# Redistributing side work over the tiles of an expert mixer: dense product, sample lookup, projection chain

### What does this kernel compute?

```python
def one(xt):                                  # a block of 128 tokens; t = 1024 prompt + 32 sample tokens
    q = (xt @ w_query).reshape(blk, PEER_HEADS, 2, D_KEY // 2)
    s = jnp.einsum('thcd,cnd->thcn', q, sub_keys).astype(jnp.float32)
    s1, i1 = lax.top_k(s[:, :, 0], PEER_TOPK)
    s2, i2 = lax.top_k(s[:, :, 1], PEER_TOPK)
    cand = (s1[..., :, None] + s2[..., None, :]).reshape(blk, PEER_HEADS, PEER_TOPK * PEER_TOPK)
    ...
    sc, pos = lax.top_k(cand, PEER_TOPK)
    idx = jnp.take_along_axis(cidx, pos, axis=-1)
    g = jax.nn.softmax(sc, axis=-1)
    u = expert_u[idx]
    act = jax.nn.gelu(jnp.einsum('thkd,td->thk', u, xt).astype(jnp.float32), approximate=False)
    vv = expert_v[idx]
    return jnp.einsum('thk,thkd->td', (g * act).astype(vv.dtype), vv)
```

### What does the change do?

The dense product makes two matmuls instead of three in a step that has a score matmul (even steps 2 to 64 of a tile), and three in the others. The sample tokens' lookup (`few_tensor`, `few_vector`, `few_scalar`) moves from tile 0 to the fifth tile (k = 4), behind that tile's lookup for the next. A round of the projection chain takes 12 steps instead of 14: on each engine two pauses are one step shorter. The load of tile 1's token rows into `m` moves from behind the chain into its last round.

```diff
--- before.py
+++ after.py
@@ -1957,6 +1957,10 @@
             for a in range(1, LAST):
                 k = ORDER[a - 1]
                 rows_k = slice((k - 1) * P, k * P)
+                if a == LAST - 1:
+                    sp.wait_ge(m_turned, LAST - 1)
+                    sp.wait_ge(m_parked, 16 * (FULL - 1))
+                    sp.dma_start(m[:], t["park_m"][0:P, :]).then_inc(m_in, 16)
                 sp.wait_ge(h1_ready, 2 * (a + 1))
                 sp.dma_start(t["park_h"][rows_k, :], h1[:]).then_inc(h_parked, 16)
                 sp.wait_ge(m_ready, a + 1)
@@ -1990,7 +1994,7 @@
                     pe.wait_ge(mix_in[(a + 1) % 2], 16 * (a // 2 + 1))
                     pe.wait_ge(h1_ready, 2 * a)
                     turn(pe, mix_of(a)).then_inc(turned, 1)
-                yield from pause(3)
+                yield from pause(2)
                 if a > 1:
                     if a < LAST:
                         pe.wait_ge(xT_a, a + 1)
@@ -2035,14 +2039,14 @@
         def ahead_vector(dve):
             yield from pause(4)
             for a in range(1, LAST + 1):
-                yield from pause(2)
+                yield
                 if a > 1:
                     norm_vector(dve, a - 1)
                 yield
                 if a < LAST:
                     dve.wait_ge(turned, a + 1)
                     dve.tensor_copy(aT[:, 4:8, :].rearrange("p k q -> p (k q)"), pt[1][:]).then_inc(xT_v, 1)
-                yield from pause(3)
+                yield from pause(2)
                 if a > 1:
                     take_turned(dve, a)
                     dve.tensor_copy(mT[:, 4:8, :].rearrange("p k q -> p (k q)"), pt[1][:]).then_inc(mT_v, 1)
@@ -2063,8 +2067,9 @@
 
         def score_tensor(pe, k, burst, every):
             pe.wait_ge(ranked, PAIRS * k)
+            if k == FULL + 2:
+                pe.wait_ge(few_ranked, 1)
             if k == 1:
-                pe.wait_ge(few_ranked, 1)
                 pe.wait_ge(mT_a, 1 + ORDER.index(1) + 1)
                 pe.wait_ge(mT_v, 1 + ORDER.index(1) + 1)
             elif k < FULL:
@@ -2096,7 +2101,7 @@
             else:
                 yield from pause(2)
                 yield from score_tensor(pe, k, 1, 2)
-            yield from pause(4 if k == 1 else 50)
+            yield from pause(4 if k == 1 else 50 if k < FULL else 26)
             if k < FULL:
                 pe.wait_ge(ranked, PAIRS * (k + 1))
                 pe.wait_ge(m_in, 16 * k)
@@ -2104,7 +2109,7 @@
             yield
 
         def look_scalar(act, k):
-            yield from pause(58 if k == 1 else 84)
+            yield from pause(49 if k == 1 else 84)
             act.wait_ge(ranked, PAIRS * (k + 1))
             act.wait_ge(negated, k)
             for h in range(PH):
@@ -2142,9 +2147,22 @@
 
 
 
+        def dense_burst(step):
+
+            scoring = 2 <= step % SLOTS <= 2 * GRP * KT and step % 2 == 0
+            return BURST - 1 if scoring else BURST
+
+        DENSE_UP_TO = [0]
+        while DENSE_UP_TO[-1] < BLOCKS * KT:
+            DENSE_UP_TO.append(DENSE_UP_TO[-1] + dense_burst(len(DENSE_UP_TO) - 1))
+
+        def dense_step(done):
+
+            return next(step for step in range(len(DENSE_UP_TO) - 1) if DENSE_UP_TO[step + 1] >= done)
+
         def dense_tensor(pe):
 
-            done = 0
+            done, step = 0, 0
             for b in range(BLOCKS):
                 pe.wait_ge(block_in[b % 3], 16 * (b // 3 + 1))
                 if b == 0:
@@ -2159,14 +2177,15 @@
                     if c == KT - 1:
                         mm.then_inc(h_dots, 1)
                     done += 1
-                    if done % BURST == 0:
+                    if done == DENSE_UP_TO[step + 1]:
+                        step += 1
                         yield
 
         def dense_scalar(act):
 
             step, lag = 0, 2
             for b in range(BLOCKS):
-                at = (KT * (b + 1) - 1) // BURST + lag
+                at = dense_step(KT * (b + 1)) + lag
                 yield from pause(at - step)
                 step = at
                 act.wait_ge(h_dots, b + 1)
@@ -2200,11 +2219,8 @@
 
         def rows_load(sp, k):
 
-            if k == 1:
-                sp.wait_ge(m_turned, LAST)
-            elif k < FULL:
+            if 1 < k < FULL:
                 sp.wait_ge(copied, FIRST_ROW[k])
-            if k < FULL:
                 sp.wait_ge(m_parked, 16 * (FULL - 1))
                 sp.dma_start(m[:], t["park_m"][(k - 1) * P:k * P, :]).then_inc(m_in, 16)
             sp.wait_ge(h_parked, 16 * (LAST - 1))
@@ -2327,7 +2343,7 @@
                                      op1=ALU.mult).then_inc(few_m, 1)
 
         def few_tensor(pe):
-            pe.wait_ge(ranked, 1)
+            pe.wait_ge(ranked, PAIRS * (FULL + 2))
             for c in range(KT):
                 for q in range(GRP):
                     mm = pe.matmul(pk[0][quarter(q)].rearrange("p j n -> p (j n)"), few_T[:, c, :],
@@ -2338,22 +2354,22 @@
                 yield
 
         def few_vector(dve, v):
+            yield from pause(12)
             dve.wait_ge(few_scored, 1)
             for step, _ in enumerate(search(dve, 0, v, pk[0], few_ranked, 1, 0)):
-                if step == 6:
-                    first_divide(dve, v, PAIRS - 1)
                 if step not in (3, 8):
                     yield
             v.settle()
             dve.tensor_copy(idx_few[:], idx_f[:, 0:QUADS]).then_inc(few_idx, 1)
             dve.tensor_scalar(neg[:, 0:2], best[:, 0:2, 0], -1.0, None, ALU.mult).then_inc(few_negated, 1)
-            yield from pause(5)
+            yield from pause(3)
             dve.wait_ge(few_grown, 2)
             v.step(dve.reciprocal(total[:, 0:2], total[:, 0:2]))
             flat = gate_few[:].rearrange("p (h k) -> p h k", h=2)
             dve.tensor_tensor(flat, flat, wide(total[:, 0:2], [P, 2, TOPK]), ALU.mult).then_inc(few_gates, 1)
 
         def few_scalar(act):
+            yield
             act.wait_ge(few_ranked, 1)
             act.wait_ge(few_negated, 1)
             flat = gate_few[:].rearrange("p (h k) -> p h k", h=2)
@@ -2409,7 +2425,9 @@
                     if step not in (3, 8):
                         yield
                 yield from first_found(dve, v, n)
-            yield from few_vector(dve, v)
+            yield from pause(4)
+            first_divide(dve, v, PAIRS - 1)
+            yield from pause(4)
 
         def rest_scalar(act):
             yield from pause(12)
@@ -2418,7 +2436,6 @@
                 yield from pause(6)
                 yield from first_gates(act, n)
                 yield from pause(3)
-            few_scalar(act)
 
 
 
@@ -2814,7 +2831,9 @@
         def beside(k, look, few, end, dense):
 
             if k == 0:
-                return [look(1), few] if few is not None else [look(1)]
+                return [look(1)]
+            if k == FULL:
+                return [after(look(k + 1), few)]
             return [look(k + 1) if k + 1 < LAST else end(k)] + ([dense] if k < FULL else [])
 
         with nc.Block() as block:
@@ -2844,7 +2863,7 @@
                 sp.dma_start(mT4.rearrange("p c q -> p (c q)"), t["park_mT"]).then_inc(mT_in, 16)
                 for b in range(3):
                     block_load(sp, b)
-                starts = {(k - 1) * SLOTS * BURST // KT: k for k in range(1, FULL)}
+                starts = {DENSE_UP_TO[(k - 1) * SLOTS] // KT: k for k in range(1, FULL)}
                 for b in range(BLOCKS):
                     if b in starts:
                         stored_out(sp, starts[b])
@@ -2929,7 +2948,7 @@
                     elif k == LAST - 1:
                         sides = [scale_gate(act), ends(end_scalar, act, k)]
                     else:
-                        sides = beside(k, lambda n: look_scalar(act, n), None, lambda n: ends(end_scalar, act, n), dense)
+                        sides = beside(k, lambda n: look_scalar(act, n), few_scalar(act), lambda n: ends(end_scalar, act, n), dense)
                     end = FIRST_PAIR[k + 1]
                     if k < LAST:
                         act.wait_ge(gates_out, GRP * GRP * k)
@@ -2997,7 +3016,7 @@
                     if k == 0:
                         sides = [ahead_vector(dve), after(rest, look_vector(dve, 1, v))]
                     else:
-                        sides = beside(k, lambda n: look_vector(dve, n, v), None, lambda n: ends(end_vector, dve, n), iter(()))
+                        sides = beside(k, lambda n: look_vector(dve, n, v), few_vector(dve, v), lambda n: ends(end_vector, dve, n), iter(()))
                     n = TILE_CALLS[k]
                     if k == FULL:
                         dve.wait_ge(consts, 16)
```

### What does the profiler show before the change?

The page is one execution under the profiler, slowest core; times in us unless marked ns, Lnnn a source line. Parts: engine busy times, 40 slices in busy tenths (PEclk is TensorE's granted clock), DMA queues, the critical chain, the costliest instruction groups (busy, mean ns, idle before and its releaser), DMA issues. The chain is left out here.

```text
span 3452.5 us, 35720 instructions
## 1 busy us (share of the span) xinstructions
PE 2869.3 (83%) x11604; PEld 1082.2 (31%) x11604; DVE 1708.3 (49%) x4812; ACT 876.0 (25%) x2510; POOL 1193.7 (35%) x1243
## 2 busy tenths in 40 slices
PE   8999967869667569999999999999656676757985
PEld 3455533436222213333333333333101010102322
DVE  5335345535878735554355544456547263632235
ACT  2222215423342422224222242222410000012214
POOL 0000013311333333333332333333356576755552
PEclk9999978989878779999999999999768595957996
DMA  3499738954999999999999999999999999999997
GB/s 106 121 334 341 231 122 329 364 216 178 372 362 384 374 390 386 371 393 422 401 379 372 383 422 398 381 373 379 413 420 418 418 416 414 407 413 357 418 368 321
DMA packets 294500, 1214.07 MB, mean 352 GB/s; under 512 B 33893, under 2 KB 73530, under 8 KB 224338
## 3 DMA queue, kind: packets, MB, share of 16 engines
q0 software_dynamic: 165008, 917.14, 66.5%
q1 hardware_dynamic: 124010, 286.33, 23.2%
q10 hardware_dynamic: 5296, 8.32, 0.7%
HBM read 1150.20 MB, written 133.10 MB: 372 GB/s over the span
## 5 line engine op out<-in xcount | busy, mean ns | idle before, releaser
L2904 POOL DMA_INDIRECT ex_ring<-in_expert_uv,ex_idx_cur x512 | 567.7, 1109 | 1218.9 <-PE ex_acc L3093 1036.2
L3019 DVE CUSTOM_DVE_ANT_0 ex_ring<-ex_ring,ex_rows 128x1024 f32<-128x1024 f32 x544 | 664.2, 1223 | 638.2 <-DMA ex_ring<-in_expert_uv,ex_idx_cur 599.3
L2158 PE MATMUL ex_pt<-ex_wo 128*128 128x512 f32 x2048 | 914.6, 596 | 0.0
L3093 PE MATMUL ex_acc<-ex_ring,ex_diag 128*32 128x512 f32 x4096 | 648.2, 714 | 276.3 <-DVE ex_diag L3026 173.2
L2908 POOL DMA_INDIRECT ex_ring<-mid_expert_vh,ex_idx_cur x512 | 491.0, 959 | 307.0 <-PE ex_acc L3093 205.1
L2158 PEld LDWEIGHTS ex_pt<-ex_wo 128*128 128x128 f32 x2048 | 382.9, 190 | 517.7 <-issue 517.7
L3026 DVE SCALAR_TENSOR_TENSOR ex_diag<-ex_ring,ex_gate_cur,ex_pick_row 128x32 f32<-128x32 f32 x512 | 127.3, 251 | 454.9 <-DMA ex_ring<-mid_expert_vh,ex_idx_cur 376.3
L3093 PEld LDWEIGHTS ex_acc<-ex_ring,ex_diag 128*32 128x32 f32 x4096 | 89.4, 116 | 765.6 <-DVE ex_diag L3026 398.1
L2175 ACT ACTIVATE ex_wo<-ex_pt 128x512 f32<-128x512 f32 x128 | 76.5, 597 | 795.3 <-PE ex_pt L2158 710.4
L349 PE MATMUL pj_bank<-pj_aT,pj_wbuf 128*128 128x512 f32 x512 | 226.7, 598 | 5.1 <-DVE pj_aT L546 5.1
L2946 ACT ACTIVATE ex_act_out<-ex_dots 128x2 f32<-128x2 f32 x272 | 54.1, 199 | 400.3 <-DVE ex_dots L3019 399.7
(11 more groups left out here) (451 smaller groups left out, 2789.8 us busy)
## 6 DMA issues: line engine op xcount, KB each, us to landing
mid_expert_vh<-in_expert_uv SPq DMA_DIRECT2D x32, 2048.0 KB
ex_wo<-in_uT SPq DMA_DIRECT2D x128, 512.0 KB, 8.5
mid_expert_vh<-ex_wo SPq DMA_DIRECT2D x128, 256.0 KB, 11.6
at_ring<-in_cache_kT SPq DMA_DIRECT2D x64, 256.0 KB, 7.5
at_ring<-in_cache_kT POOLq DMA_DIRECT2D x64, 256.0 KB, 6.2
at_ring<-in_cache_v SPq DMA_DIRECT2D x64, 256.0 KB, 8.5
at_ring<-in_cache_v POOLq DMA_DIRECT2D x64, 256.0 KB, 6.3
pj_wbuf<-in_w_in SPq DMA_DIRECT2D x6, 2048.0 KB, 19.2
```

The lines of the kernel that those rows point to most:

```text
L2158: mm = pe.matmul(pt[b % 2][:], block_buf[b % 3][:, c, :], mT4[:, c, :], start=(c == 0), stop=(c == KT - 1))
L2904: pool.indirect_dma_start(ring_flat[:, at:at + 2 * D], None, t["expert_uv"], index).then_inc(came[slot], 16)
L3019: dve.tensor_tensor_reduce(out=u, in0=u, in1=rows[:, j, :], scale=1.0, scalar=0.0, op0=ALU.mult, op1=ALU.add, accum_out=dots[:, f % HALVES ...
L3093: mm = pe.matmul(acc[n][quarter(j), :], diag[:, q % HALVES, p, :], value_row(c)[:, n * 512:(n + 1) * 512], start=False, stop=last <= 2, ti ...
```

### How fast was the old version?

| before | |
|---|---|
| time, median of 3 runs (lowest to highest) | 3463.76 us (3455.98 to 3467.13) |
| span of the profiled execution | 3452.5 us |
| busy: TensorE, VectorE, ScalarE, GpSimd | 83%, 49%, 25%, 35% |
| DMA moved | 1214.07 MB, mean 352 GB/s |
| GB/s in the page's slices 30 to 34 of 40 | 420 418 418 416 414 |
| first matmul of tile 0, tile 1, tile 4, by the seed of `acc` (L3073) | 854.31, 1264.01, 2553.75 us |

### What was expected?

The prediction took TensorE as the limit of the scoring steps in tiles 1 to 3. Its terms, -60 - 12 + 6 = -66 us, gave 3398 us, range 3372 to 3430 us, with chance 0.91 of faster.

### Faster or slower?

The edit saved 1.6% of the run time.

| | before | after |
|---|---|---|
| time, median of 4 runs (lowest to highest) | 3459.87 us (3455.77 to 3467.13) | 3403.36 us (3401.94 to 3404.62) |
| span of the profiled execution | 3452.5 us | 3399.8 us |

The kernel is faster by 56.5 us, a ratio of 0.9838 with a 95% interval of 0.982 to 0.9856. The forecast was 3398 us. (One more run of the kernel before has joined the three above, so its median reads 3459.87 us here; in the experiments it is 3458.82 us, the median of 13 runs.)

The account below looks back on a forecast made before the run.

Parts of the forecast that it names:

- The limit of tiles 1 to 3: Scoring steps of tiles 1 to 3: TensorE, busy 1188 of 1191 us, is the limit, despite a DMA share of 1.00.
- Minus 82 us from 96 pairs of scoring steps: Tiles 1 to 3: one dense matmul fewer makes each scoring pair 6.35 us instead of 7.20, 82 us less.
- plus 22 us for 32 dense steps moved into tile 3: Tile 3: the 96 matmuls return as 32 dense steps, each pair 6.35 us instead of 4.99, 22 us more.
- Minus 12 us in tile 0: Tile 0: without the sample's search and with an earlier chain end, the 8.02 us row wait and a little more go.
- Plus 6 us in tile 4: Tile 4: the sample's search returns for about 2 us; dense stores ending near the first gathers cost about 4 us.
- The way to the other side: Tiles 1 to 4: late dense stores hold back tile 4's gathers, DMA already full; about 20 us lost, 3484 us; slower 0.04.
- The rival's other half: Tiles 1 to 3: the DMA queues already give all they can, so nothing is gained there; chance of slower 0.04.
- the first two terms: Net 60 us less from the dense matmuls of tiles 1 to 3, and 12 us less in tile 0.
- the third: Tile 4: 6 us more, from the sample's search and the late dense stores.

### Why was the prediction right, and where a size was off?

The main cause is the dense matmul taken out of each pair of scoring steps (two steps of which one has a score matmul), in a stretch that TensorE paced. With the new dense schedule alone the kernel took 3400.08 us against 3458.82 us (ratio 0.9844); with everything but that schedule 3460.46 us against the same 3458.82 us (1.0003). The whole change gave 3403.36 us against 3459.87 us (0.9838).

- **The limit of tiles 1 to 3.** The prediction took TensorE as the limit of the scoring steps, since it was busy 1188 of 1191 us at the full granted clock, against a DMA share of 1.00. That was right. When the gathers of those tiles brought 7 KB a row instead of 8 KB, the kernel before kept tile 2 at 443.61 us while its traffic fell from 392 to 354 GB/s. The DMA share fell only from 1.00 to 0.96. The share of 1.00 was no sign that the DMA was the limit; the rate, 20 to 30 GB/s under what later stretches moved (418), showed rightly that it was not. The Trainium skill, "Perfetto Trace Analysis", section "Identifying the Most-Contended Engine", says that with 16 DMA engines their occupancy misleads and that HBM utilization is to be used instead. These runs agree on the occupancy: it read 1.00 and 0.96 where the rate fell by a tenth and the tile's time not at all.
- **Minus 82 us from 96 pairs of scoring steps, plus 22 us for 32 dense steps moved into tile 3, net minus 60 us.** The mechanism was right. The pair fell from 7.20 to 6.34 us as forecast, and tiles 1 to 3 together by 55.6 us in the changed kernel and 55.0 us with the schedule alone. The 4 to 5 us between lie mostly in tiles 1 and 2, which lost 25.3 and 25.2 us where 32 x 0.85 = 27.2 us were counted. TensorE's busy time there fell as counted (by 27.6 and 27.3 us), but its idle time rose: in tile 1 from 1.7 us (446.94 - 445.23) to 4.0 us (421.64 - 417.66), in tile 2 from 1.2 to 3.3 us. Part of it is a wait for a load of the dense product's weights that the trace of the kernel before does not have, the second line here, from TensorE's timeline after the change:

```profile
1630.28 1.98 PE L2176 MATMUL ex_pt<-ex_wo 128*128 128x512 f32 x4
1634.80 3.70 PE L2176 MATMUL ex_pt<-ex_wo 128*128 128x512 f32 x8 [2.54 <-DMA ex_wo<-in_uT]
```

  With gathers of 7 KB the changed kernel's tile 1 took 418.1 us instead of 421.6, TensorE's idle time was 1.2 us in tiles 1 and 2, and this wait was gone: at 408 to 413 GB/s the traffic has begun to hold TensorE up, by 2 to 4 us a tile. The prediction had held that the 411 GB/s it asked of the DMA were just inside the limit, and put no cost to it. (Its divisor of 1229 us should be 1191 + 95 - 60 = 1226 us, which makes 412 GB/s.)
- **Minus 12 us in tile 0.** This term was wrong: no gain is shown. The prediction took the 8.02 us that TensorE waited for the rows of tile 1, and VectorE's load of 294 us, for time on the path. Three profiles with the new tile 0 give 404, 410 and 408 us, three with the old one 410, 408 and 409 us, and everything but the dense schedule gave a ratio of 1.0003. The wait of 8.02 us did go and VectorE's work in the tile fell by 14 us. What the prediction left out is that the loads which wait for the chain's end come earlier with it. Those for the dense product (3.5 MB) were issued at 1203 us instead of 1237 us, among the tile's last gathers instead of in the pause behind them, and the DMA there moved 419 GB/s instead of 381. The last gather went out 404 to 410 us after the tile's first instead of 397 to 398 us. So the pause until tile 1's first gather shrank from 25 to 15 or 16 us, and that gather, which waits for TensorE to finish tile 0's last calls, came after 420 to 426 us instead of 423 to 425 us. This account is read from the traces and not tested by a run. It doesn't make the tile bound by traffic alone: gathers of 7 KB in tile 0 shortened it by 13.6 to 15.5 us before and by under 10 us after the change, where, if traffic alone set its length, a tenth of the tile's 151 MB would have been worth some 40 us. VectorE's wait for the root of the norm grew too (3.0 to 22.9 us); what it costs, and how the shorter chain and the moved lookup share in all this, stays open.
- **Plus 6 us in tile 4.** The forecast held 2 us for the sample's lookup and 4 us for the late dense stores. The schedule alone made the tile 3.1 us longer (195.9 to 199.0), with the first gather waiting 8.93 us for the stores; everything but the schedule, with the lookup in the tile, 1.5 us (197.4); both together 3.0 us. They don't add; the tile moved 416 to 418 GB/s in all of these cases.
- **The way to the other side.** The prediction's strongest rival, a late dense product that holds back the gathers of tile 4, did occur, and cost 3 us. The wait itself was 7 to 9 us, so most of it was hidden behind gathers already in the ring. The rival's other half, that the DMA already gave all it could in tiles 1 to 3, falls with the 7 KB gathers.

In sum: -55.6, nothing shown in tile 0, +3.0, against a forecast of -60, -12 and +6; the misses of the first two terms were set off in part by the third. That 3398 us came within 6 us of 3403.36 us is in part luck: the forecast took 66 us off a median of 3463.76 us, while the kernel gained 56.5 us on a median that four runs put at 3459.87 us.

### What carries over to other kernels?

Where two streams of matmuls share a stretch that TensorE paces, count the instructions of each step, and move work from the full steps to those where TensorE waits: here 96 matmuls, which took 0.85 us each where they were and about 0.23 us each where they went (16 pairs of steps longer by 1.36 us), gave 55 us. Judge whether the DMA is the limit by its rate against the best rate of the same trace, not by a share of 1.00. A wait that vanishes from the trace isn't time won until the tile that held it is shorter in more than one profile; ask which transfers start earlier with it, and what they run into.

### What did the runs show of the hardware?

With a tenth fewer bytes the DMA share fell only from 1.00 to 0.96 or 0.97 in the kernel before, and from 1.01 to 0.98 in the changed one (413 to 375 GB/s): in these runs the share hardly followed the bytes. Dense and score matmuls, with the gathered values' accumulation between them, ran through tiles 1 and 2 at 6.34 to 6.35 us a pair of steps with the granted clock at 0.99 to 1.00, that is at 2.4 GHz; in tile 0, where TensorE waits between its runs, the clock was 0.76 to 0.81 on average.
